# An encoder layer on eight cores: keys and values of a tile computed in one run of 256-column products, in two shared PSUM banks

### What does this kernel compute?

```python
u = adaln_modulate(x, shift1, scale1)
proj = u @ w_in[l]                               # 1024 -> 512 (q) + 128 (k) + 128 (v) + 1024 (glu)
q, k, v, glu = jnp.split(proj, split_cols, axis=-1)
q = rms_norm(q.reshape(b, s, N_HEADS, HEAD_DIM), q_norm_g[l])
k = rms_norm(k.reshape(b, s, N_KV_HEADS, HEAD_DIM), k_norm_g[l])
v = v.reshape(b, s, N_KV_HEADS, HEAD_DIM)        # 2 heads of 64
q = apply_axial_rope(q, rope)
k = apply_axial_rope(k, rope)
attn = gqa_attention(q, k, v)
...
x = layer_norm(ALPHA * x + gate1 * mixed, ...)   # mixed: attention and convolution groups through w_o
...
x = layer_norm(ALPHA * x + gate2 * ffn, ...)     # gated MLP
```

### Which lines change?

K and V of a tile become one run of products. For the first three blocks of 128 tokens one product has 256 columns, keys and values side by side; for the fourth, eight products of 128 columns make the values and then eight make the keys. The results stand side by side in banks 2 and 3, so that each bank holds keys and values of two blocks. Step 3 of T comes behind the whole run. The copy of V now waits for the end of the run, the gain of K on VectorE also waits for the copy of V, and G in bank 3 also waits for the gain of K.

```diff
@@ -412,6 +412,10 @@
         def vcol(c):
             return vecs[:, c:c + 1]
 
+        def kv_psum(i):
+
+            return ps[:, 2:4, :].rearrange("p b c -> p (b c)").rearrange("p (t w h d) -> p w h t d", t=4, w=2, h=2)[:, i, :, :, :]
+
         eps_col = vcol(V_EPS)
         ENGS = ("pe", "dve", "act", "pool", "sp")
 
@@ -892,7 +896,8 @@
                             mm = e.transpose(psb(TBANK[kp])[:, kk * 512 + t * 128:kk * 512 + t * 128 + n], x_[:n, t, kc * 128:(kc + 1) * 128], ident[:n, :n])
                     mm.then_inc(S("pe_T"), 1)
 
-            def stage_K(p):
+            def stage_KV(p):
+
                 u = uT(p)
                 k = KVN[p]
                 e.wait_ge(S("ut_a"), 3 * (p + 1))
@@ -901,23 +906,18 @@
                     e.wait_ge(S("wkv_in"), 16)
                 else:
                     e.wait_ge(S("rp_kg"), KUNIT[KVP[k - 1]] + 1)
-                    e.wait_ge(S("glu_h"), sum(len(GS[q]) for q in range(p)))
-                for t in range(4):
-                    for kc in range(8):
-                        mm = e.matmul(ps[:, 2, t * 128:(t + 1) * 128], lhsT=u[:, kc, t * 128:(t + 1) * 128], rhs=w_in[:, kc, 512:640], start=(kc == 0), stop=(kc == 7))
-                mm.then_inc(S("rp_src"), 1)
-
-            def stage_V(p):
-                u = uT(p)
-                k = KVN[p]
-                if k >= 1:
-
                     e.wait_ge(S("v_cp"), k)
                     e.wait_ge(S("glu_h"), sum(len(GS[q]) for q in range(p)))
-                for t in range(4):
+                for t in range(3):
                     for kc in range(8):
-                        mm = e.matmul(ps[:, 3, t * 128:(t + 1) * 128], lhsT=u[:, kc, t * 128:(t + 1) * 128], rhs=w_in[:, kc, 640:768], start=(kc == 0), stop=(kc == 7))
+                        e.matmul(ps[:, 2 + t // 2, (t % 2) * 256:(t % 2) * 256 + 256], lhsT=u[:, kc, t * 128:(t + 1) * 128], rhs=w_in[:, kc, 512:768], start=(kc == 0), stop=(kc == 7))
+
+                for kc in range(8):
+                    mm = e.matmul(ps[:, 3, 384:512], lhsT=u[:, kc, 384:512], rhs=w_in[:, kc, 640:768], start=(kc == 0), stop=(kc == 7))
                 mm.then_inc(S("pe_v"), 1)
+                for kc in range(8):
+                    mm = e.matmul(ps[:, 3, 256:384], lhsT=u[:, kc, 384:512], rhs=w_in[:, kc, 512:640], start=(kc == 0), stop=(kc == 7))
+                mm.then_inc(S("rp_src"), 1)
 
             def stage_Q(p, t):
                 n = g_rows(p)
@@ -950,6 +950,7 @@
                     e.wait_ge(S("wg_in"), 16)
                 if GBANK[(q, i)][0] == 3:
                     e.wait_ge(S("v_cp"), kv_before(p + 1))
+                    e.wait_ge(S("rp_kg"), KUNIT[KVP[kv_before(p + 1) - 1]] + 1)
                 else:
                     e.wait_ge(S("rp_kg"), sum(1 for x_ in RPOS if x_ <= p))
                 if u >= 2:
@@ -971,11 +972,9 @@
                 if p + 1 < NPOS:
                     stage_T(p + 1, (0, 1, 2))
                 if p != HALO:
-                    stage_K(p)
+                    stage_KV(p)
                 if p + 1 < NPOS:
                     stage_T(p + 1, (3,))
-                if p != HALO:
-                    stage_V(p)
                 if p >= 1 and p - 1 != HALO:
                     flush_X(KUNIT[p - 1] + 1)
                 for (q, t) in QS[p]:
@@ -1383,7 +1382,9 @@
                     e.wait_ge(S("rp_t2"), r - 1)
                     e.wait_ge(S("rp_t2a"), r - 1)
                 if t is None:
-                    src = ps[:, 2, :].rearrange("p (t h d) -> p h t d", t=4, h=2)
+
+                    e.wait_ge(S("v_cp"), KVN[g] + 1)
+                    src = kv_psum(0)
                     dst = r_kg[b].rearrange("p (h t) d -> p h t d", h=2)
                     gain = gkq[:, 0, :].unsqueeze(1).unsqueeze(1).broadcast_to([128, 2, 4, 64])
                 else:
@@ -1958,11 +1959,11 @@
                     ev.then_inc(S("ut_a"), 1)
 
             def st_v(p):
-                e.wait_ge(S("pe_v"), KVN[p] + 1)
+                e.wait_ge(S("rp_src"), KUNIT[p] + 1)
                 if p == 0:
                     e.wait_ge(S("vx_one"), 1)
                 k0 = 4 * TOK[p]
-                e.activation(out=Vx[:, k0:k0 + 4, :, 0:64], in_=ps[:, 3, :].rearrange("p (t h d) -> p t h d", t=4, h=2), func=AF.Identity).then_inc(S("v_cp"), 1)
+                e.activation(out=Vx[:, k0:k0 + 4, :, 0:64], in_=kv_psum(1).rearrange("p h t d -> p t h d"), func=AF.Identity).then_inc(S("v_cp"), 1)
 
             def rope_sq(r):
                 g, t = RU[r]
```

### Where does the old version spend its time?

One profiled execution on the slowest core, in us unless ns is written; L12 is line 12 of the kernel. 1 busy time (PEld: TensorE's weight loads), 2 busy tenths in 40 slices (PEclk: granted clock), 3 DMA queues, 4 the chain that ended last, 5 costly groups with the idle time before them and its releaser, 6 DMA issues.

```text
span 2146.7 us, 47222 instructions; the slowest of 8 cores (2113.5 to 2146.7 us)
## 1 busy us (share of the span) xinstructions
PE 1650.7 (77%) x16564; PEld 853.1 (40%) x16774; DVE 1116.8 (52%) x1994; ACT 1462.9 (68%) x1747; POOL 354.2 (17%) x307
## 2 busy tenths in 40 slices
PE   1666657588776779779889788899878998976655
PEld 1555445355444436333334343334333333433222
DVE  2667665415555320558742656662355774256763
ACT  1777765477887878676767678788868878763320
POOL 2236555016425000200000210000030000011000
PEclk9887878598888776989999989999989999998978
DMA  9943430586986205312236212114511223532336
GB/s 220 216 137 105 146 104 12 89 128 110 166 155 169 80 2 171 116 56 74 70 101 195 100 46 60 55 60 146 179 60 50 70 64 101 178 112 96 92 113 191
DMA packets 131895, 235.83 MB, mean 110 GB/s; under 512 B 18320, under 2 KB 75440, under 8 KB 130644
## 3 DMA queue, kind: packets, MB, share of 16 engines
q1 hardware_dynamic: 111364, 186.08, 28.6%
q0 software_dynamic: 20304, 46.71, 11.7%
HBM read 236.41 MB, written 34.09 MB: 126 GB/s over the span
## 4 chain that ended last, share of the span: by engine, by line
PE 48%; DVE 20%; ACT 11%; issue 10%; DMA 5%; POOL 2%; SPq 2%; DVEq 1%; POOLq 0%; ACTq 0%
PE ps L1013 12%; PE ps L1000 11%; PE ps L1267 8%; PE ps L1289 6%; ACT arena L2050 5%; DMA arena<-x_rot 3%; DVE arena L1824 2%; DVE arena L1826 2%; DVE arena L1835 2%; ACT arena L1945 2%; PE ps L1202 2%; PE ps L1065 1%; PE ps L907 1%; PE ps L892 1%; PE ps L959 1%
## 5 line engine op out<-in xcount | busy, mean ns | idle before, releaser
L2050 ACT ACTIVATE arena<-ps 128x1024 bf16<-128x1024 f32 x1024 | 1027.5, 1029 | 294.3 <-PE ps L1000 263.6
L1000 PE MATMUL ps<-arena 64*128 64x512 bf16 x2048 | 435.0, 419 | 138.2 <-ACT arena L2050 136.0
L1013 PE MATMUL ps<-arena 128*128 128x65 bf16 x8192 | 461.2, 202 | 38.7 <-DVE arena L1534 24.7
L1013 PEld LDWEIGHTS ps<-arena 128*128 128x128 bf16 x8192 | 331.6, 102 | 304.6 <-issue 304.2
L1267 PE MATMUL ps<-arena 128*128 128x512 bf16 x1308 | 360.8, 390 | 38.2 <-DVE arena L1826 27.0
L1000 PEld LDWEIGHTS ps<-arena 64*128 64x128 bf16 x2048 | 105.0, 94 | 464.6 <-issue 448.7
L1289 PE MATMUL ps<-arena 128*128 128x512 bf16 x653 | 177.6, 387 | 36.7 <-DVE arena L1835 23.4
L848 POOL DMA_DIRECT2D out<-arena x16 | 8.8, 547 | 1052.0 <-DVE arena L1879 1052.0
L1267 PEld LDWEIGHTS ps<-arena 128*128 128x128 bf16 x1408 | 113.6, 100 | 122.9 <-issue 55.0
L1826 DVE SCALAR_TENSOR_TENSOR arena<-ps,arena 128x510 f32<-128x510 f32 x176 | 131.8, 749 | 18.7 <-DVE arena L1824 0.5
L1824 DVE SCALAR_TENSOR_TENSOR arena<-ps,arena 128x511 f32<-128x511 f32 x176 | 131.9, 750 | 18.3
(11 more groups left out here) (146 smaller groups left out, 1894.2 us busy)
## 6 DMA issues: line engine op xcount, KB each, us to landing
arena<-wup_s SPq DMA_DIRECT2D x220, 256.0 KB, 2.7
arena<-wdn_s SPq DMA_DIRECT2D x176, 256.0 KB, 3.1
arena<-x_rot SPq DMA_DIRECT2D x32, 1024.0 KB, 10.7
wup_s<-w_up_p POOLq DMA_DIRECT2D x4, 2816.0 KB, 28.2
arena<-w_dn_p SPq DMA_DIRECT2D x22, 512.0 KB, 4.4
arena<-w_ada_p POOLq DMA_DIRECT2D x8, 1024.0 KB, 12.3
arena<-x_rot SPq DMA_DIRECT2D x16, 512.0 KB, 3.8
x_s<-arena POOLq DMA_DIRECT2D x16, 512.0 KB, 2.9
```

Of the source, the lines that this page charges most:

```text
L1000: mm = e.matmul(ps[:, 2 * (G % 2) + kv, :], lhsT=kT[hp, kt * 128:(kt + 1) * 128], rhs=qT[hp, qb, :], start=True, stop=True)
L1013: mm = e.matmul(ps[:, 4 + kv, j * 65:(j + 1) * 65], lhsT=P[G % NP][:, kv, j * 128:(j + 1) * 128], rhs=Vx[:, kt, kv, :], start=(kt == 0 and ...
L2050: e.activation(out=P[G % NP], in_=ps[:, 2 * (G % 2):2 * (G % 2) + 2, :], func=AF.Exp, scale=0.125).then_inc(S("exp_rdy"), 1)
```

### How fast was the old version?

| | before |
|---|---|
| median of 3 runs | 2142.93 us (2140.22 to 2145.99) |
| the profiled execution, its own time | 2148.28 us |
| its span, slowest core (core 0) | 2146.7 us |
| spans of the cores | 2113.5 to 2146.7 us |
| PE, ACT, DVE busy, share of the span | 77%, 68%, 52% |
| PE busy, 64 to 120, 120 to 180, 180 to 240, 240 to 300, 300 to 360 us | 39.90, 39.45, 40.30, 43.53, 33.04 us |
| ACT busy in the same stretches | 42.15, 43.77, 43.85, 46.14, 36.39 us |

### What did the forecast say?

In the first stage no engine is full; a loop through all of them sets the pace. 7 x 1.3 + 8 x 0.15 - 1, about +9 us, gives 2152 us, range 2143 to 2161.

### Faster or slower?

The kernel needs nearly the same time, 0.43% more.

The kernel after takes 2153.51 us in the median of 20 runs, the kernel before 2143.03 us in 20 runs beside it. The ratio is 1.0043, with a 95% interval of 1.0025 to 1.0061: about 9 us more, between 5 and 13.

The account below looks back on a forecast made before the run.

Parts of the forecast that it names:

- The width of the products gains nothing: First stage, keys and values on TensorE: a tile still streams 8192 columns; only weight loads go, and they were hidden.
- 1 us saved in the run, as it would meet the clock where the keys had: Key and value products on TensorE: the new run starts in the same place, clock low after idle time; 1 us saved in all.
- The copy of V ends at the same time, the gain and the move come behind it: ScalarE and VectorE, first stage: copy ends near 254.1, then gain (0.69) and move (0.99); offset about 1.1 us later.
- Step 3 behind V as a mere swap with the square: Before the copy of V: step 3 of the transposes no longer delays it, the square now precedes it; end still near 254.1.
- Seven even positions at 1.3 us, the odd ones near nothing: Loop of the first stage: 1.1 to 1.4 us lost at seven even positions; a ScalarE table load hides all but 0.15 at odd.

### Why was the prediction right, and where its terms were off?

The cause of the slower time is that the rotary chain of the keys waits for the values. With one run and shared banks, the square of K on ScalarE starts only when the whole run is done, and the gain of K on VectorE only when V has been copied. On core 0 ScalarE's idle time before its squares grew from 36.7 to 79.2 us (29.2 us of the growth had stood before the copy of V until then, so 13.3 us are new) and VectorE's before its gains from 24.4 to 50.9 us. The first stage became 10.8 to 13.8 us longer on four cores, and the kernel 0.43% slower (0.25 to 0.61%), about 9 us. A kernel with the old products and the old two banks, given only the new order and the new waits, lost the same: ratio 1.0044 (1.0023 to 1.0065). With the new order alone, step 3 of the transposes behind the values and no new wait, nothing was lost: 0.9981 (0.9961 to 1.0002).

**Time and direction.** Forecast were 2152 us and a loss of 9 us; measured were 2153.5 us and, by the ratio, a loss of about 9 us. The direction and its mechanism were right; that the size fits so closely is luck, as the terms below show.

**The width of the products gains nothing: held.** The forecast said that 24 products of 256 columns and 16 of 128 stream the same 8192 columns as 64 of 128 and gain nothing from their width, as the weight loads that go were hidden. In the trace of the kernel before, the 32 weight loads of a tile's values take 1.83 us, beside the 1.95 us of their products. Splitting the wide products again left the time where it was, 2154.1 us, ratio 1.0061 (1.0038 to 1.0083) against 1.0043 (1.0025 to 1.0061). The Trainium skill, page "TensorE: Matmul & The Clock Gate", section "Wait — 56ns, not 53.3ns?", gives a fixed 2.5 ns for each product at the high clock; by it, 24 fewer products would save an estimated 0.06 us a tile, 1 us in all. In the trace of the kernel after, at the high clock, a group of eight products of 128 columns starts 0.45 us behind the group before it, 56 ns for each product, which agrees; 1 us is less than these runs resolve.

**1 us saved in the run, as it would meet the clock where the keys had: wrong in sign for TensorE's time.** TensorE spent 83.8 to 86.8 us on keys and values on the four cores, where it had spent 79.3 to 80.8. The trace puts this on the clock. Below are stretches of 2 us of core 0, before and then after, from the transposes of one tile on; the columns are the length, the busy time of TensorE, its weight loads, VectorE, ScalarE and GpSimd, each with its count, then the granted clock (0.50 in both first rows), the share of the DMA engines and their GB/s:

```profile
247.90:249.90 2.00, 2.00 (x22) 2.00 (x20) 2.00 (x4) 2.00 (x4) 2.00 (x5) 0.50 1.02 418
249.90:251.90 2.00, 2.00 (x38) 2.00 (x37) 1.91 (x4) 1.93 (x4) 2.00 (x5) 0.97 1.06 354
```

```profile
250.10:252.10 2.00, 2.00 (x14) 1.59 (x13) 2.00 (x5) 2.00 (x4) 2.00 (x5) 0.50 0.96 391
252.10:254.10 2.00, 2.00 (x13) 1.47 (x11) 1.84 (x4) 1.30 (x2) 2.00 (x5) 0.56 1.02 376
```

Both tiles start their transposes after 3.3 us of idle TensorE, at 245.96 and 248.11 us. Four to six microseconds after that start the clock is at 0.97 (2.4 GHz nearly throughout) before and at 0.56 (mostly 1.2 GHz) after. This tile is one of sixteen, and the rise moves from tile to tile in both kernels: the 32 key products took 1.95 to 3.57 us before, the 24 wide ones 2.78 to 5.28 after. Width is not what delays it, since the split products took 80.6 to 86.9 us on cores 0 to 3; the old products in the new order, with separate banks, took 79.5 to 81.1. Over all eight cores the two sorts overlap (77.3 to 84.9 us in the four kernels with separate banks, 80.6 to 86.9 with shared banks and split products), though the means do not: 80.1 to 80.9 against 84.6. Why the clock rose later on the whole in the two kernels with shared banks stays open, and so does what it cost: the kernel that lost the same time with separate banks had no such growth.

**The copy of V ends at the same time, the gain and the move come behind it: right in kind, mis-sized.** In the tile that the forecast was read from, counted from the start of its transposes, the copy ended 9.01 us behind them instead of 8.14, because of the longer run (5.26 us where keys and values had taken 4.5); the offset started 1.84 us later and ended 1.44 later instead of the forecast 1.1, and the normalising came 1.44 later instead of 1.1 to 1.4. But the forecast put the delay on the gain waiting for the copy. Built up one by one, in one execution each, the largest piece is the square waiting for the end of V: moving step 3 of the transposes behind V brought the first attention product forward by 4.4 us (mean of eight cores), the wait of the square put it back by 8.9, the wait of the gain by 3.3 and the shared banks by 2.3; the last two are no larger than chance could make them. In times, the ratios to before go 0.9981, 1.0028, 1.0044 and 1.0061; neighbours among the last three overlap in their intervals, the first two do not.

**Step 3 behind V as a mere swap with the square: perhaps undervalued.** The forecast let it give back only what the square takes from the copy. Alone it brought the first attention product forward by 4.4 us in the one execution read; its time, 0.9981 of before (0.9961 to 1.0002), leaves open whether that is a gain, and in the one tile looked at the larger part of the earlier copy was the clock.

**Seven even positions at 1.3 us, the odd ones near nothing: the sum held by luck, its terms did not.** From the transposes of tile 1 to those of the last tile, core 0 lost 6.3 us (273.45 to 279.73 us), unevenly: between -0.2 and +1.3 us at the even positions 2 to 14, of which only the tile read for the forecast reached 1.3, and between -1.2 and +1.4 at the others. The seven even ones make 3.1 us together where the forecast had 9.1, the others 3.2 where it had 1.2. Another 5.1 us fell behind the last transposes, where the forecast had nothing special. Cores 1 to 3 show the same: 3.4 to 6.2 us up to the last transposes, 5.3 to 6.9 behind them. The keys of the last tile, the end of the values (before) and of the run (after), the gain of K, the square of Q behind it and the first attention product, before (355 to 384 us) and after (362 to 396 us), core 0:

```profile
363.30 3.25 PE L907 MATMUL ps<-arena 128*128 128x128 bf16 x32 [1.78 <-DVE arena L1447]
...
366.39 1.95 PE L919 MATMUL ps<-arena 128*128 128x128 bf16 x32
...
367.61 0.69 DVE L1393 TENSOR_TENSOR arena<-ps,arena 128x512 f32<-128x512 f32 x1 [4.46 <-ACT arena L1979]
...
370.73 0.60 ACT L1979 ACTIVATE arena<-ps 128x512 f32<-128x512 f32 x1 [1.20 <-DVE arena L1419]
...
380.13 1.03 PE L1000 MATMUL ps<-arena 64*128 64x512 bf16 x4 [1.31 <-DVE arena L1464]
```

```profile
370.71 5.28 PE L913 MATMUL ps<-arena 128*128 128x256 bf16 x24 [1.43 <-DVE arena L1448]
...
376.63 0.66 PE L919 MATMUL ps<-arena 128*128 128x128 bf16 x8
...
378.63 0.69 DVE L1394 TENSOR_TENSOR arena<-ps,arena 128x512 f32<-128x512 f32 x1 [8.07 <-ACT arena L1966]
...
381.75 0.60 ACT L1980 ACTIVATE arena<-ps 128x512 f32<-128x512 f32 x1 [2.73 <-DVE arena L1420]
...
390.92 1.04 PE L999 MATMUL ps<-arena 64*128 64x512 bf16 x4 [2.07 <-DVE arena L1465]
```

The gain starts 7.92 us behind the start of the keys instead of 4.31, the square of Q 11.04 instead of 7.43, and attention 20.21 instead of 16.83. Of the 3.6 us of the gain, 1.5 are the run itself, which took 6.58 us here where keys and values had taken 5.04. No next tile follows that could take up any of the delay, and 3.4 us of it reach the end of the stage.

**What was not tried.** Shared banks without the wait of the gain for the copy: ScalarE and VectorE would then read the same bank at once. The Trainium skill, page "PSUM — Partial Sum Buffer", section "PSUM bank collisions raise a hardware error ⚠️", says that two engines may not access one bank, in the same group of 32 partitions, at the same time, reads included; no run here shows it.

### What carries over to other kernels?

Two results that different engines read can cost a wait when they are put into one PSUM bank or into one run of products, as they did here: before merging them, look whose chain starts at the earlier end. Here keys had a long chain and values a short one, and finishing the keys first let that chain run under the value products; merging gave that up for weight loads that had been hidden. A delay in a loop over all engines is best read over all its passes and at the loop's exit, not multiplied from one tile: the tile read for the forecast lost 1.3 us, the seven positions of its kind 3.1 together.

### What did the hardware show beyond that?

TensorE's clock rose at different times behind the same idle gap and the same transposes: 3.3 us of idle time and 24 transposes of 2.72 us stood before the run in both kernels, and the stretch from 4 to 6 us behind the start of the transposes had a granted clock of 0.97 (2.4 GHz nearly throughout) before and 0.56 (mostly 1.2 GHz) after. Single products of 256 columns took between 269 and 421 ns on core 0, the shortest and longest of 384. With the same 8192 columns a tile, TensorE spent 80.6 us before and 86.1 after on core 0 (60 to 400 us), a term that no count of columns shows.
